# Interleaving the input norm with the gated convolution in a hybrid encoder block on eight cores

## The chip, the cores and the metric

One Trainium2 chip, eight cores. Each core computes one batch element of 4096 positions on its own; the cores do not exchange data. The metric is the time of the slowest core in device microseconds.

## The reference, cut to what matters

```python
h = rms_norm(x, g_mix_pre)                      # stage 1a
u = h @ w_mix_in                                # (4096 x 1024) @ (1024 x 3072)
b_gate, c_gate, h_in = split(u[..., :1536], 3)  # stage 1b
y = b_gate * dwconv3(c_gate * h_in, conv_w)
y_conv = rms_norm(y in 8 groups of 64, g_conv_out)
y_att = diff_attention(u[..., 1536:], ...)      # stage 2, 4 heads
x = x + rms_norm(concat(y_conv, y_att) @ w_mix_out, g_mix_post)   # stage 3
f = conv_glu_ffn(rms_norm(x, g_ffn_pre), ...)
x = x + rms_norm(f, g_ffn_post)
```

`dwconv3` is a centred convolution of width 3 over positions, one filter for each channel.

## The kernel before

Channels lie on partitions and positions along the free dimension. The host hands over x transposed. The program is a list of operations for each of five engines; a small scheduler (`Sched`) derives the semaphore waits from the resources that an operation reads and writes. Every engine executes its operations in the order in which they were added. A DMA resource is complete when all DMAs added so far under its key have landed. `S.barrier()` makes every engine wait for the last operation of all the others and for all DMAs.

At the start the GpSimd queue issues eight DMAs that convert `w_in` from float32 to bfloat16 into the scratch tensor `win_s` (line 346), while SP loads `par` and `cb`.

Stage 1a (lines 381 to 396) normalises x in eight chunks of 512 positions. For each chunk SP loads `xt` (2 MB, two buffers), ScalarE squares eight tiles into `sqb` (line 386), TensorE sums them over channels with eight matmuls against `ones_d` into bank 6 or 7 (line 389), ScalarE makes the reciprocal root with Ln and Exp (`rstd_from`, lines 369 and 371), and VectorE writes eight tiles of `hT` in bfloat16 (line 393). All eight squares of a chunk are one resource, so the first of its matmuls waits for the last square. Then comes a barrier.

Stage 1b (lines 411 to 487) loads the convolution part of `win_s` into `wc` with three DMAs of 1 MB (line 415), and then runs 36 iterations: 9 windows of up to 512 columns (510 new ones each, the ninth has 18 columns) times 4 channel groups. One iteration i is three pieces:

- `p1b_mm(i)`: 24 matmuls into three banks, 0 to 2 or 3 to 5 by the parity of i (line 440)
- `p1b_chain(i)`: ScalarE copies a bank to `hsb` (451); VectorE makes `chb` (452), three operations on `zb` (454, 456, 459) and `yb` (462); ScalarE squares to `ysq` (464); TensorE sums that over groups of 64 channels in one matmul, here the "stat matmul", into bank 6 or 7 (466)
- `p1b_final(i)`: ScalarE's Ln and Exp of the stat bank, and VectorE's write of `yconv` (476)

The order written out by hand before is `mm(i+1)`, `chain(i)`, `final(i-1)`. Window w needs chunks w-1 and w of `hT`. After stage 1b there is a barrier, then SP loads the first attention weights `wq` (line 526) and GpSimd starts the casts of `w_out`, `w_up` and `w_down` (from line 645).

In SBUF, `yconv`, `yatt` and `hT` stand one after another, and the buffers of stage 1a and those of stage 1b share the region behind `hT` (from `OFF_T`); that is why there is a barrier between the two.

Of the kernel before, what the change touches and what calls it, by code (L numbers as in the profile page):

```python
# [22 lines left out]
PE, ACT, DVE, POOL, SP = "tensor", "scalar", "vector", "gpsimd", "sync"  # L23
# [264 lines left out]
def build_program(stop_after=None, n_heads=4):  # L288
    nc = bass.Bass("TRN2", target_bir_lowering=False)
# [19 lines left out]
    S = Sched(nc)  # L309
    A = SBAlloc(nc)  # L310
# [6 lines left out]
    sm = A.alloc("sm", [128, 16], F32)  # L317
    lt = A.alloc("lt", [128, 128], F32)
    yconv = A.alloc("yconv", [128, 4, S_LEN + 2], BF16)
    yatt = A.alloc("yatt", [128, 4, S_LEN + 2], BF16)  # L320
    OFF_H = A.off
    hT = A.alloc("hT", [128, 8, S_LEN + 2], BF16)
# [22 lines left out]
    for k in range(8):  # L345
# [11 lines left out]
          reads=[R_sm], writes=[R_sm])  # L357
    S.add(DVE, lambda e: e.tensor_scalar(sm[:, 1:2], par[:, P_GSUB:P_GSUB + 1], 1.0 - LAMBDA_INIT, None, op0=ALU.mult),
          reads=[R_par, R_sm], writes=[R_sm])
    for buf, nk, rr in ((hT, 8, R_hpad), (yconv, 4, R_ypad), (yatt, 4, R_ypad)):  # L360
        S.add(POOL, lambda e, buf=buf: e.memset(buf[:, :, 0:1], 0.0), writes=[rr])
        S.add(POOL, lambda e, buf=buf: e.memset(buf[:, :, S_LEN + 1:S_LEN + 2], 0.0), writes=[rr])

# [3 lines left out]
    def rstd_from(bank, ncols, eps, msb, R_msb):  # L367
        ecol = sm[:, 6:7] if eps == 1e-6 else sm[:, 7:8]
        S.add(ACT, lambda e: e.activation(msb[:, 0:ncols], ps[bank][:, 0:ncols], AF.Ln, bias=ecol, scale=1.0),
              reads=[R_ps[bank], R_sm], writes=[R_msb])  # L370
        S.add(ACT, lambda e: e.activation(msb[:, 0:ncols], msb[:, 0:ncols], AF.Exp, scale=-0.5),
              reads=[R_msb], writes=[R_msb])
# [5 lines left out]
    R_xt = [Res("xt0"), Res("xt1")]  # L378
    R_sqb = [Res("sqb0"), Res("sqb1")]
    R_msb = [Res("msb0"), Res("msb1")]  # L380
    for c in range(NCH):
        b = c % 2
        S.add(SP, lambda e, c=c, b=b: e.dma_start(out=xt[b][:, :, :], in_=xT3[:, :, c * 512:(c + 1) * 512]),
              writes=[R_xt[b]], dma_key=f"xt{b}")
        for k in range(8):
            S.add(ACT, lambda e, b=b, k=k: e.activation(sqb[b][:, k, :], xt[b][:, k, :], AF.Square),
                  reads=[R_xt[b]], writes=[R_sqb[b]])
        for k in range(8):
            S.add(PE, lambda e, b=b, k=k: e.matmul(ps[6 + b][:, :], ones_d, sqb[b][:, k, :], start=(k == 0), stop=(k == 7)),
                  reads=[R_sqb[b], R_cb], writes=[R_ps[6 + b]])  # L390
        rstd_from(6 + b, 512, 1e-6, msb[b], R_msb[b])
        for k in range(8):
            S.add(DVE, lambda e, b=b, k=k, c=c: e.scalar_tensor_tensor(
                hT[:, k, 1 + c * 512:1 + (c + 1) * 512], xt[b][:, k, :], pcol(P_GPRE + k), msb[b][:, :],
                op0=ALU.mult, op1=ALU.mult),
                reads=[R_xt[b], R_msb[b], R_par], writes=[R_h[c]])
    if stop_after == "p1a":
        S.finish(); S.emit(); return nc
    S.barrier()

    def win(w):
        c0 = OWN * w
# [14 lines left out]
    NB1 = 2  # L417
    hsb = [A.alloc(f"hsb{i}", [128, 512], F32) for i in range(NB1)]
    chb = [A.alloc(f"chb{i}", [128, 512], F32) for i in range(NB1)]
    zb = [A.alloc(f"zb{i}", [128, 512], F32) for i in range(NB1)]  # L420
    yb = [A.alloc(f"yb{i}", [128, 512], F32) for i in range(NB1)]
    ysq = [A.alloc(f"ysq{i}", [128, 512], BF16) for i in range(NB1)]
# [10 lines left out]
    def p1b_mm(i):  # L433
        w, fc = its[i]
        c0, n = win(w)
        hres = [R_h[c] for c in chunks_of(c0, n)] + [R_hpad]
        for g in range(3):
            bank = (i % 2) * 3 + g
            for k in range(8):
                S.add(PE, lambda e, bank=bank, g=g, k=k, fc=fc, c0=c0, n=n: e.matmul(  # L440
                    ps[bank][:, 0:n], wc[:, k, g * 512 + fc * 128:g * 512 + (fc + 1) * 128], hT[:, k, c0:c0 + n],
                    start=(k == 0), stop=(k == 7)),
                    reads=[R_wc] + hres, writes=[R_ps[bank]])

    def p1b_chain(i):
        w, fc = its[i]
        c0, n = win(w)
        b = i % NB1
        bB, bC, bH = (i % 2) * 3, (i % 2) * 3 + 1, (i % 2) * 3 + 2
        m = n - 2  # L450
        S.add(ACT, lambda e: e.activation(hsb[b][:, 0:n], ps[bH][:, 0:n], AF.Copy), reads=[R_ps[bH]], writes=[R_hsb[b]])
        S.add(DVE, lambda e: e.tensor_tensor(chb[b][:, 0:n], ps[bC][:, 0:n], hsb[b][:, 0:n], op=ALU.mult),
              reads=[R_ps[bC], R_hsb[b]], writes=[R_chb[b]])
        S.add(DVE, lambda e: e.tensor_scalar(zb[b][:, 0:m], chb[b][:, 1:n - 1], pcol(P_CW + fc * 3 + 1), None, op0=ALU.mult),
              reads=[R_chb[b], R_par], writes=[R_zb[b]])
        S.add(DVE, lambda e: e.scalar_tensor_tensor(zb[b][:, 0:m], chb[b][:, 0:m], pcol(P_CW + fc * 3 + 0), zb[b][:, 0:m],
                                                     op0=ALU.mult, op1=ALU.add),
              reads=[R_chb[b], R_zb[b], R_par], writes=[R_zb[b]])
        S.add(DVE, lambda e: e.scalar_tensor_tensor(zb[b][:, 0:m], chb[b][:, 2:n], pcol(P_CW + fc * 3 + 2), zb[b][:, 0:m],
                                                    op0=ALU.mult, op1=ALU.add),  # L460
              reads=[R_chb[b], R_zb[b], R_par], writes=[R_zb[b]])
        S.add(DVE, lambda e: e.tensor_tensor(yb[b][:, 0:m], ps[bB][:, 1:n - 1], zb[b][:, 0:m], op=ALU.mult),
              reads=[R_ps[bB], R_zb[b]], writes=[R_yb[b]])
        S.add(ACT, lambda e: e.activation(ysq[b][:, 0:m], yb[b][:, 0:m], AF.Square), reads=[R_yb[b]], writes=[R_ysq[b]])
        sb_ = 6 + (i % 2)
        S.add(PE, lambda e: e.matmul(ps[sb_][:, 0:m], blk64, ysq[b][:, 0:m], start=True, stop=True),
              reads=[R_ysq[b], R_cb], writes=[R_ps[sb_]])

    def p1b_final(i):
        w, fc = its[i]  # L470
        c0, n = win(w)
        b = i % NB1
        m = n - 2
        rstd_from(6 + (i % 2), m, 1e-6, rb[b], R_rb[b])
        yres = [R_yc[fc][c] for c in chunks_of(c0 + 1, m)]
        S.add(DVE, lambda e: e.scalar_tensor_tensor(yconv[:, fc, c0 + 1:c0 + 1 + m], yb[b][:, 0:m], pcol(P_GCONV + fc),
                                                    rb[b][:, 0:m], op0=ALU.mult, op1=ALU.mult),
              reads=[R_yb[b], R_rb[b], R_par], writes=yres)

    p1b_mm(0)  # L480
    for i in range(len(its)):
        if i + 1 < len(its):
            p1b_mm(i + 1)
        p1b_chain(i)
        if i > 0:
            p1b_final(i - 1)
    p1b_final(len(its) - 1)
    if stop_after == "p1b":
        S.finish(); S.emit(); return nc
    S.barrier()  # L490

    A.off = OFF_T
    kT = [A.alloc(f"kT{m}", [128, S_LEN], BF16) for m in range(2)]
# [418 lines left out]
```

How the kernel before makes its waits and increments, by code:

```python
            def run(e, eng):  # L142
                for o in self.ops[e]:
                    for d in o.waits:
                        if d.dkey is not None:
                            eng.wait_ge(dsems[d.dkey], d.dcnt)
                        else:
                            ep = (d.gcount - 1) // EPOCH
                            eng.wait_ge(esems[d.eng][ep], d.gcount - ep * EPOCH)
                        self.n_waits += 1
                    if o.fn is None:
                        continue
                    ins = o.fn(eng)
                    if o.dkey is not None:
                        ins.then_inc(dsems[o.dkey], 16)
                    elif o.signal:
                        ep = (o.gcount - 1) // EPOCH
                        ins.then_inc(esems[e][ep], 1)
```

The softmax here doesn't subtract the row's maximum and nothing guards it: scores larger than these inputs give would overflow.

## Time and profile before

| | us |
|---|---|
| runs before | 4407.89 and 4046.59 (median 4227.24) |
| profiled execution, whole | 4009.44 |
| profiled execution, span of the slowest core | 4007.9 |
| all eight cores, span | 3971.3 to 4007.9 |
| TensorE busy | 3040.2 (76%) |
| ScalarE busy | 1989.1 (50%) |
| VectorE busy | 1585.9 (40%) |
| GpSimd busy | 455.8 (11%) |

The two dies are alike (median spans 3991.3 and 3991.7 us). The profile is of core 1. Times in the timeline count from the start of its span. A granted clock of 1.00 means 2.4 GHz for TensorE, 0.50 means 1.2 GHz. In rows of the timeline the length given is that of all instructions of the row together, and instructions of one engine can overlap by some tenths of a microsecond, so starts are the safer thing to subtract. Shares of busy time are averages over stages; for this change the stretch from 0 to about 420 us counts.

### The profile page before, as it was taken

How to read it: one execution, taken by the hardware profiler on the slowest of the kernel's cores; microseconds unless marked ns; L12 is line 12 of the kernel's file. 1: busy time of each engine (PE TensorE's matmuls, PEld its weight loads, DVE VectorE, ACT ScalarE, POOL GpSimd, SP SyncE). 2: the span in 40 equal slices, each digit the busy share in tenths (PEclk: the TensorE clock that was granted, in tenths of full speed). 3: DMA queues.
4: the chain of work that ended last, by engine and by line, in shares of the span. 5: the costliest groups of instructions: out<-in, count | busy, mean ns of one | idle time of the engine just before them, and what ended most of it. 6: DMA issues, size and time to landing. Idle time of an engine off the chain costs nothing.

```text
span 4007.9 us, 55681 instructions; the slowest of 8 cores (3971.3 to 4007.9 us)
## 1 busy us (share of the span) xinstructions
PE 3040.2 (76%) x14860; PEld 1358.8 (34%) x14860; DVE 1585.9 (40%) x1969; ACT 1989.1 (50%) x3268; POOL 455.8 (11%) x400
## 2 busy tenths in 40 slices
PE   1387788888888888889788877786869696958662
PEld 0133433434333343334433333332323242423232
DVE  2366123222322132232322226473737465565642
ACT  2233466765666756667576654251515153433422
POOL 0000000000000000000000002231323223232220
PEclk7599889988889988899898988988889797979785
DMA  8300562000000000000000004555545363544557
GB/s 166 101 1 1 88 92 36 1 9 3 1 2 1 10 2 1 1 1 3 1 2 1 1 11 117 120 119 124 115 101 123 96 144 100 129 106 110 129 118 166
DMA packets 669852, 245.90 MB, mean 61 GB/s; under 512 B 632624, under 2 KB 648112, under 8 KB 668464
## 3 DMA queue, kind: packets, MB, share of 16 engines
q1 hardware_dynamic: 662928, 216.65, 23.1%
q0 software_dynamic: 6624, 25.69, 4.6%
q8 instruction: 134, 2.20, 0.2%
q14 instruction: 166, 1.36, 0.1%
HBM read 251.22 MB, written 42.47 MB: 73 GB/s over the span
## 4 chain that ended last, share of the span: by engine, by line
PE 61%; DVE 19%; DMA 9%; issue 5%; ACT 5%; POOL 1%; DVEq 0%; SPq 0%; ACTq 0%; POOLq 0%
PE ps L804 16%; PE ps L619 10%; PE ps L594 10%; PE ps L621 10%; PE ps L845 5%; DVE zcp L631 5%; DMA wd<-wdn_s 3%; DMA yT<-mixsb 3%; PE ps L747 2%; DMA xt<-xT 2%; DVE mixsb L861 2%; DVE xw L771 2%; PE ps L575 2%; PE ps L538 1%; PE ps L551 1%
## 5 line engine op out<-in xcount | busy, mean ns | idle before, releaser
L613 ACT ACTIVATE pT<-ps 128x512 bf16<-128x512 f32 x2048 | 1212.0, 597 | 331.7 <-PE ps L594 219.3
L619 PE MATMUL ps<-pT,vt 128*128 128x512 bf16 x2048 | 808.2, 395 | 61.5 <-ACT pT L613 61.3
L621 PE MATMUL ps<-pT,cb 128*128 128x512 bf16 x2048 | 804.3, 393 | 12.4 <-DVE zcp L627 12.4
L594 PE MATMUL ps<-qA,kT 72*128 72x512 bf16 (+1 forms) x1344 | 457.8, 356 | 14.4 <-DVE qB L581 14.4
L594 PE MATMUL ps<-qB,kT 72*128 72x512 bf16 (+3 forms) x1088 | 395.1, 363 | 19.6 <-DVE qB L581 19.6
L804 PE MATMUL ps<-h,wg 128*128 128x512 bf16 (+1 forms) x1584 | 363.8, 365 | 51.5 <-DVE h L781 21.2
L804 PE MATMUL ps<-h,wu 128*128 128x512 bf16 (+1 forms) x1584 | 352.3, 365 | 16.3 <-ACT g L812 4.8
L845 PE MATMUL ps<-at,wd 128*128 128x510 bf16 (+1 forms) x1584 | 317.6, 355 | 41.1 <-DMA wd<-wdn_s 34.7
L579 DVE CAST qA<-ps 64x512 bf16<-64x512 f32 x64 | 44.0, 688 | 702.7 <-PE ps L575 701.7
L619 PEld LDWEIGHTS ps<-pT,vt 128*128 128x128 bf16 x2048 | 206.3, 101 | 324.4 <-issue 136.3
L822 POOL TENSOR_TENSOR at<-sg,u 128x510 bf16<-128x510 f32 (+1 forms) x198 | 228.1, 1152 | 556.1 <-PE ps L804 274.8
L621 PEld LDWEIGHTS ps<-pT,cb 128*128 128x128 bf16 x2048 | 205.5, 100 | 249.3 <-issue 53.9
L626 DVE COPY ocp<-ps 128x512 f32<-128x512 f32 x64 | 43.9, 686 | 568.2 <-PE ps L619 410.4
L747 PE MATMUL ps<-yconv,wo 128*128 128x512 bf16 (+1 forms) x288 | 78.7, 400 | 215.0 <-DVE mixsb L752 197.3
L812 ACT ACTIVATE u<-ps,par 128x510 f32<-128x510 f32 (+1 forms) x198 | 144.8, 731 | 181.7 <-PE ps L804 180.5
L804 PEld LDWEIGHTS ps<-h,wg 128*128 128x128 bf16 x1584 | 145.5, 99 | 243.8 <-issue 86.0
L845 PEld LDWEIGHTS ps<-at,wd 128*128 128x128 bf16 x1584 | 142.0, 98 | 215.4 <-issue 60.7
L631 DVE RECIPROCAL zcp<-zcp 128x512 f32<-128x512 f32 x64 | 214.0, 3344 | 0.0
L804 PEld LDWEIGHTS ps<-h,wu 128*128 128x128 bf16 x1584 | 147.0, 100 | 191.0 <-issue 32.1
L732 POOL MEMSET xw<- 128x8 f32 x1 | 0.1, 112 | 1742.0 <-DVE yatt L640 1742.0
L852 ACT ACTIVATE sq<-mixsb 128x510 bf16<-128x510 f32 (+1 forms) x72 | 41.9, 582 | 314.4 <-DVE mixsb L850 314.4
L812 ACT ACTIVATE g<-ps,par 128x510 f32<-128x510 f32 (+1 forms) x198 | 144.4, 729 | 106.8 <-PE ps L804 105.9
(97 smaller groups left out, 3164.0 us busy)
## 6 DMA issues: line engine op xcount, KB each, us to landing
wg<-wup_s SPq DMA_DIRECT2D x198, 256.0 KB, 4.0
wu<-wup_s SPq DMA_DIRECT2D x198, 256.0 KB, 4.0
wd<-wdn_s SPq DMA_DIRECT2D x72, 704.0 KB, 5.2
xt<-xT SPq DMA_DIRECT2D x8, 2048.0 KB, 21.1
yT<-mixsb SPq DMA_DIRECT2D x8, 2040.0 KB, 13.1
xw<-xT SPq DMA_DIRECT2D x7, 2048.0 KB, 16.4
wup_s<-w_up POOLq DMA_DIRECT2D x8, 1408.0 KB, 13.0
win_s<-w_in POOLq DMA_DIRECT2D x8, 768.0 KB, 12.8
```

The source lines that it names most:

```text
L575: S.add(PE, lambda e, k=k: e.matmul(ps[GB][:, :], wq[wb][:, k, 0:128], hT[:, k, 1 + qc * 512:1 + (qc + 1) * 512], start=(k == 0), stop=(k ...
L594: S.add(PE, lambda e: e.matmul(ps[bank][:, lo:hi], lhs, qt[0:72, lo:hi], start=start, stop=stop), reads=rd, writes=[R_ps[bank]])
L613: S.add(ACT, lambda e: e.activation(pT[pb][:, :], ps[bank][:, :], AF.Exp, scale=0.125), reads=[R_ps[bank]], writes=[R_pT[pb]])
L619: S.add(PE, lambda e: e.matmul(ps[OB[m]][:, :], vt[:, kb * 128:(kb + 1) * 128], pT[pb][:, :], start=(kb == 0), stop=(kb == 31)), reads=[R_ ...
L621: S.add(PE, lambda e: e.matmul(ps[ZB[m]][:, :], ones1, pT[pb][:, :], start=(kb == 0), stop=(kb == 31)), reads=[R_cb, R_pT[pb]], writes=[R_ ...
L631: S.add(DVE, lambda e, m=m: e.reciprocal(zcp[m][:, :], zcp[m][:, :]), reads=[R_zcp[m]], writes=[R_zcp[m]])
L747: S.add(PE, lambda e, bank=bank, k=k, m=m, src=src, c0=c0, n=n: e.matmul(ps[bank][:, 0:n], wo[:, k, m * 128:(m + 1) * 128], src[:, k % 4, ...
L771: S.add(DVE, lambda e, m=m, n=n: e.scalar_tensor_tensor(xw[:, m, 0:n], mixsb[:, m, 0:n], pcol(P_GPOST + m), xw[:, m, 0:n], op0=ALU.mult, o ...
L804: S.add(PE, lambda e, bank=bank, wt=wt, k=k: e.matmul(ps[bank][:, 0:n], wt[:, k, :], h2[:, k, 0:n], start=(k == 0), stop=(k == 7)), reads= ...
L812: S.add(ACT, lambda e, bank=bank, dst=dst, cidx=cidx: e.activation(dst[:, 0:m_], ps[bank][:, 1:n - 1], AF.Identity, bias=pcol(P_FB + cidx) ...
L822: S.add(POOL, lambda e: e.tensor_tensor(at[:, j, 0:m_], sg[b2][:, 0:m_], u0[b2][:, 0:m_], op=ALU.mult), reads=[R_sg[b2], R_u0[b2]], writes ...
L845: S.add(PE, lambda e, bank=bank, b=b, j=j: e.matmul(ps[bank][:, 0:m_], wd[b][:, j, :], at[:, j, 0:m_], start=(j == 0), stop=(j == 21)), re ...
```

## The change

The loop of stage 1a becomes a function `p1a(c)`, and the barrier behind it goes. The buffers `wc`, `hsb` and `chb` move into the region of `yatt`, which is not written before the attention stage, and `zb`, `yb`, `ysq` and `rb` are placed behind the buffers of stage 1a. The zeroing of `yatt`'s two pad columns moves behind the barrier after stage 1b. The `wc` loads are now added before the first x load. Stage 1a sums into bank 7 alone, stage 1b's stat matmul into bank 6 alone, and an iteration's order becomes `mm(i+1)`, `final(i-1)`, `chain(i)`. The written order is then chunk 0, chunk 1, iterations 0 to 3, chunk 2, iterations 4 to 7, and so on to chunk 7, iterations 24 to 27, and the last eight iterations.

```diff
--- before.py
+++ after.py
@@ -317,6 +317,7 @@
     sm = A.alloc("sm", [128, 16], F32)
     lt = A.alloc("lt", [128, 128], F32)
     yconv = A.alloc("yconv", [128, 4, S_LEN + 2], BF16)
+    OFF_YA = A.off
     yatt = A.alloc("yatt", [128, 4, S_LEN + 2], BF16)
     OFF_H = A.off
     hT = A.alloc("hT", [128, 8, S_LEN + 2], BF16)
@@ -357,7 +358,7 @@
           reads=[R_sm], writes=[R_sm])
     S.add(DVE, lambda e: e.tensor_scalar(sm[:, 1:2], par[:, P_GSUB:P_GSUB + 1], 1.0 - LAMBDA_INIT, None, op0=ALU.mult),
           reads=[R_par, R_sm], writes=[R_sm])
-    for buf, nk, rr in ((hT, 8, R_hpad), (yconv, 4, R_ypad), (yatt, 4, R_ypad)):
+    for buf, nk, rr in ((hT, 8, R_hpad), (yconv, 4, R_ypad)):
         S.add(POOL, lambda e, buf=buf: e.memset(buf[:, :, 0:1], 0.0), writes=[rr])
         S.add(POOL, lambda e, buf=buf: e.memset(buf[:, :, S_LEN + 1:S_LEN + 2], 0.0), writes=[rr])
 
@@ -378,7 +379,7 @@
     R_xt = [Res("xt0"), Res("xt1")]
     R_sqb = [Res("sqb0"), Res("sqb1")]
     R_msb = [Res("msb0"), Res("msb1")]
-    for c in range(NCH):
+    def p1a(c):
         b = c % 2
         S.add(SP, lambda e, c=c, b=b: e.dma_start(out=xt[b][:, :, :], in_=xT3[:, :, c * 512:(c + 1) * 512]),
               writes=[R_xt[b]], dma_key=f"xt{b}")
@@ -386,17 +387,14 @@
             S.add(ACT, lambda e, b=b, k=k: e.activation(sqb[b][:, k, :], xt[b][:, k, :], AF.Square),
                   reads=[R_xt[b]], writes=[R_sqb[b]])
         for k in range(8):
-            S.add(PE, lambda e, b=b, k=k: e.matmul(ps[6 + b][:, :], ones_d, sqb[b][:, k, :], start=(k == 0), stop=(k == 7)),
-                  reads=[R_sqb[b], R_cb], writes=[R_ps[6 + b]])
-        rstd_from(6 + b, 512, 1e-6, msb[b], R_msb[b])
+            S.add(PE, lambda e, b=b, k=k: e.matmul(ps[7][:, :], ones_d, sqb[b][:, k, :], start=(k == 0), stop=(k == 7)),
+                  reads=[R_sqb[b], R_cb], writes=[R_ps[7]])
+        rstd_from(7, 512, 1e-6, msb[b], R_msb[b])
         for k in range(8):
             S.add(DVE, lambda e, b=b, k=k, c=c: e.scalar_tensor_tensor(
                 hT[:, k, 1 + c * 512:1 + (c + 1) * 512], xt[b][:, k, :], pcol(P_GPRE + k), msb[b][:, :],
                 op0=ALU.mult, op1=ALU.mult),
                 reads=[R_xt[b], R_msb[b], R_par], writes=[R_h[c]])
-    if stop_after == "p1a":
-        S.finish(); S.emit(); return nc
-    S.barrier()
 
     def win(w):
         c0 = OWN * w
@@ -408,7 +406,8 @@
         t1 = min(c0 + n - 2, S_LEN - 1)
         return list(range(t0 // 512, t1 // 512 + 1))
 
-    A.off = OFF_T
+    off_p1a_end = A.off
+    A.off = OFF_YA
     wc = A.alloc("wc", [128, 8, 1536], BF16)
     R_wc = Res("wc")
     for i in range(3):
@@ -417,6 +416,8 @@
     NB1 = 2
     hsb = [A.alloc(f"hsb{i}", [128, 512], F32) for i in range(NB1)]
     chb = [A.alloc(f"chb{i}", [128, 512], F32) for i in range(NB1)]
+    assert A.off <= OFF_H
+    A.off = off_p1a_end
     zb = [A.alloc(f"zb{i}", [128, 512], F32) for i in range(NB1)]
     yb = [A.alloc(f"yb{i}", [128, 512], F32) for i in range(NB1)]
     ysq = [A.alloc(f"ysq{i}", [128, 512], BF16) for i in range(NB1)]
@@ -462,7 +463,7 @@
         S.add(DVE, lambda e: e.tensor_tensor(yb[b][:, 0:m], ps[bB][:, 1:n - 1], zb[b][:, 0:m], op=ALU.mult),
               reads=[R_ps[bB], R_zb[b]], writes=[R_yb[b]])
         S.add(ACT, lambda e: e.activation(ysq[b][:, 0:m], yb[b][:, 0:m], AF.Square), reads=[R_yb[b]], writes=[R_ysq[b]])
-        sb_ = 6 + (i % 2)
+        sb_ = 6
         S.add(PE, lambda e: e.matmul(ps[sb_][:, 0:m], blk64, ysq[b][:, 0:m], start=True, stop=True),
               reads=[R_ysq[b], R_cb], writes=[R_ps[sb_]])
 
@@ -471,23 +472,34 @@
         c0, n = win(w)
         b = i % NB1
         m = n - 2
-        rstd_from(6 + (i % 2), m, 1e-6, rb[b], R_rb[b])
+        rstd_from(6, m, 1e-6, rb[b], R_rb[b])
         yres = [R_yc[fc][c] for c in chunks_of(c0 + 1, m)]
         S.add(DVE, lambda e: e.scalar_tensor_tensor(yconv[:, fc, c0 + 1:c0 + 1 + m], yb[b][:, 0:m], pcol(P_GCONV + fc),
                                                     rb[b][:, 0:m], op0=ALU.mult, op1=ALU.mult),
               reads=[R_yb[b], R_rb[b], R_par], writes=yres)
 
-    p1b_mm(0)
-    for i in range(len(its)):
+    def p1b_iter(i):
+        if i == 0:
+            p1b_mm(0)
         if i + 1 < len(its):
             p1b_mm(i + 1)
-        p1b_chain(i)
         if i > 0:
             p1b_final(i - 1)
+        p1b_chain(i)
+
+    p1a(0)
+    for c in range(1, NCH):
+        p1a(c)
+        for i in range(4 * (c - 1), 4 * c):
+            p1b_iter(i)
+    for i in range(4 * (NCH - 1), len(its)):
+        p1b_iter(i)
     p1b_final(len(its) - 1)
     if stop_after == "p1b":
         S.finish(); S.emit(); return nc
     S.barrier()
+    S.add(POOL, lambda e: e.memset(yatt[:, :, 0:1], 0.0), writes=[R_ypad])
+    S.add(POOL, lambda e: e.memset(yatt[:, :, S_LEN + 1:S_LEN + 2], 0.0), writes=[R_ypad])
 
     A.off = OFF_T
     kT = [A.alloc(f"kT{m}", [128, S_LEN], BF16) for m in range(2)]
```

## Rows read from the trace of the kernel before

**Rows 1.** The page's head: span, instructions and the cores' spread.

```profile
span 4007.9 us, 55681 instructions; the slowest of 8 cores (3971.3 to 4007.9 us)
```

**Rows 2.** Timeline, GpSimd's casts of w_in: start, length, engine, line, operation [idle before].

```profile
1.53 0.69 POOL L346 DMA_DIRECT2D win_s<-w_in  x1 [0.83 <-POOLq L289]
...
34.85 0.52 POOL L346 DMA_DIRECT2D win_s<-w_in  x1 [19.43 <-DMA win_s<-w_in]
43.62 0.52 POOL L346 DMA_DIRECT2D win_s<-w_in  x1 [8.25 <-DMA win_s<-w_in]
51.94 0.52 POOL L346 DMA_DIRECT2D win_s<-w_in  x1 [7.80 <-DMA win_s<-w_in]
```

**Rows 3.** The page's DMA issues: count, KB each, median us to landing.

```profile
win_s<-w_in POOLq DMA_DIRECT2D x8, 768.0 KB, 12.8
wup_s<-w_up POOLq DMA_DIRECT2D x8, 1408.0 KB, 13.0
```

**Rows 4.** The chain that ended last: start, length, what it was spent on.

```profile
1.97 26.35 DMA xt<-xT
...
126.42 9.84 DMA xt<-xT
...
166.44 5.47 DMA wc<-win_s
```

**Rows 5.** Timeline of stage 1a: one chunk and the start of the next.

```profile
108.13 5.68 ACT L386 ACTIVATE sqb<-xt 128x512 bf16<-128x512 f32 x8 [16.58 <-DMA xt<-xT]
113.95 3.57 PE L389 MATMUL ps<-sqb,cb 128*128 128x512 bf16 x8 [24.34 <-ACT sqb L386]
118.05 0.69 ACT L369 ACTIVATE msb<-ps,sm 128x512 f32<-128x512 f32 x1 [4.25 <-PE ps L389]
...
119.37 5.66 ACT L386 ACTIVATE sqb<-xt 128x512 bf16<-128x512 f32 x8
119.57 6.77 DVE L393 SCALAR_TENSOR_TENSOR hT<-xt,par,msb 128x512 bf16<-128x512 f32 x8 [21.15 <-ACT msb L371]
...
130.80 6.77 DVE L393 SCALAR_TENSOR_TENSOR hT<-xt,par,msb 128x512 bf16<-128x512 f32 x8 [4.46 <-ACT msb L371]
```

**Rows 6.** Timeline, start of stage 1b: first matmuls and first ysq.

```profile
183.07 11.79 PE L440 MATMUL ps<-hT,wc 128*128 128x512 bf16 x48 [25.82 <-DMA wc<-win_s]
...
194.36 0.63 ACT L464 ACTIVATE ysq<-yb 128x510 bf16<-128x510 f32 x1 [3.98 <-DVE yb L462]
```

**Rows 7.** Timeline of stage 1b: one iteration, from ysq to ysq.

```profile
305.62 0.63 ACT L464 ACTIVATE ysq<-yb 128x510 bf16<-128x510 f32 x1 [4.16 <-DVE yb L462]
306.15 0.67 ACT L369 ACTIVATE rb<-ps,sm 128x510 f32<-128x510 f32 x1
...
306.39 0.38 PE L466 MATMUL ps<-ysq,cb 128*128 128x510 bf16 x1 [1.02 <-ACT ysq L464]
...
306.60 5.34 PE L440 MATMUL ps<-hT,wc 128*128 128x512 bf16 x24
...
307.64 0.75 DVE L476 SCALAR_TENSOR_TENSOR yconv<-yb,par,rb 128x510 bf16<-128x510 f32 x1 [2.12 <-ACT rb L371]
308.31 0.69 DVE L452 TENSOR_TENSOR chb<-ps,hsb 128x512 f32<-128x512 f32 x1
...
312.19 0.63 ACT L464 ACTIVATE ysq<-yb 128x510 bf16<-128x510 f32 x1 [4.16 <-DVE yb L462]
```

**Rows 8.** Busy time by stretch: us, engines' busy us (instructions), granted clock, DMA share, GB/s.

```profile
200.00:300.00 100.00, 84.04 (x380) 36.47 (x378) 60.41 (x90) 35.25 (x62) 0.00 (x0) 1.00 0.00 1
...
384.00:388.00 4.00, 2.99 (x14) 1.25 (x13) 1.77 (x4) 2.32 (x4) 0.00 (x0) 1.00 0.02 4
```

**Rows 9.** Timeline, end of stage 1b and start of the attention stage.

```profile
398.58 0.63 ACT L464 ACTIVATE ysq<-yb 128x510 bf16<-128x510 f32 x1 [4.51 <-DVE yb L462]
...
399.35 0.58 PE L466 MATMUL ps<-ysq,cb 128*128 128x510 bf16 x1 [5.96 <-ACT ysq L464]
...
413.42 4.35 SPq L526 DMA_DIRECT2D wq<-win_s  x2
```

## Prediction

> **What bounds the kernel now.** The change touches only what runs before the attention stage, so the page gives the scale and the timeline gives the rest. The page's head [rows 1] says 4007.9 us on the slowest core; the profiled execution took 4009.44 us in all. Stage 1a (norm of x) and stage 1b (gated convolution) end at 413.42, where the queue SP issues the first weight load of the attention stage [rows 9]. About 10% of the kernel is open to the change.
>
> I then read the chain that ended last, to see what stage 1a waits for [rows 4]: it begins with 26.35 us for the first x chunk, and a later chunk, loaded when nothing else moved, took 9.84. The GpSimd queue converts w_in to bfloat16 in the same time [rows 2]: its eight casts are issued one at a time as the last one lands. Stage 1a is bound by transfers, then the barrier, then three wc loads from 166.44 on, and the first convolution matmul starts at 183.07 [rows 4, 6].
>
> Stage 1b I read from the timeline of one iteration [rows 7]. The square ysq starts at 305.62 and the next one at 312.19, a period of 6.57 us. TensorE has 24 matmuls in 5.34 us plus one stat matmul and waits 1.01 to 1.02 us for ysq. So the loop is not TensorE's: ysq, then Ln and Exp of the iteration before, hsb, then five VectorE operations, then ysq again, through two in-order queues. VectorE is busy 60 us of 100 and ScalarE 35 [rows 8]: neither is full. The bound is the order and latency of a chain, and what is put into this chain is paid in full.
>
> **The change, part by part.**
>
> *SP order.* The wc loads are now added before the x loads. They wait until win_s is complete, that is for all eight casts, and on SP the eight x loads stand behind that wait. Stage 1a can't start at 1.97 + 26.35 = 28.3 any more [rows 4]; it starts after casts, wc and x(0) in a row. Casts: with both x buffers full, issues stand at 34.85, 43.62 and 51.94 [rows 2], so 8.55 us each, the second a bit disturbed. Eight from 1.53: 69.9 us. Bounds: the median landing beside x loads is 12.8 us, which gives 103.9; scaling the 1408 KB casts of 13.0 us by size (768/1408) gives 7.1 each and 58.3 [rows 2, 3]. I take 69.9, because no x load competes now. wc then takes 183.07 - 166.44 = 16.6, so 86.5; x(0) takes 9.84, so 96.4 [rows 4, 6]. The queue may overlap the two, a gain of at most those 9.84.
>
> *Start of the convolution.* From the first square of a chunk to its first hT operation it is 119.57 - 108.13 = 11.44 us, then 6.77 for the eight; the next chunk's hT follows 130.80 - 119.57 = 11.23 after the first's [rows 5]. So hT(0) starts at 107.8, hT(1) at 119.1 and ends at 125.8. chb(0) stands behind hT(1) on VectorE. TensorE has then had its 24 matmuls (after the stat matmuls of chunk 1, about 117; at 0.446 us each, the slow rate of rows 5, it would be 127.7, which is 1.9 later and a bound). From chb to ysq it is 312.19 - 308.31 = 3.88 [rows 7], so ysq(0) starts at 129.8 against 194.36 [rows 6]. **Gain 64.6 us.** The removed barrier itself is inside it.
>
> *One stat bank, final before chain.* Before, ScalarE went from ysq(i) to Ln(i-1) in 0.53 us, whose stat matmul was long done. Now final(i) follows ysq(i) directly, and Ln(i) needs stat(i), which needs ysq(i). ysq to stat start is 306.39 - 305.62 = 0.77, the stat matmul 0.38 [rows 7], and the handoff to ScalarE between 0.1 and 0.53 (117.52 to 118.05 in rows 5); I take 0.16, as that case was a cold group of eight. Ln starts 1.31 after ysq and not 0.53: +0.78. yconv keeps its place, between two chains. Period 7.35. 31 full intervals: **+24.2 us**. The four short iterations and the last final wait the same way: **+3**. What the extra bank would have hidden is thus exposed each time. Behind the waiting Ln(i) on ScalarE stands hsb(i+1), and all of VectorE's chain waits for that.
>
> *Insertion of a chunk.* Chunks 2 to 7 are put between iterations, six times. ScalarE: ysq(i), eight squares, Ln and Exp of the chunk, and only then Ln(i), Exp(i), hsb(i+1). The first stat matmul of the chunk waits for the last square. VectorE: eight hT, then yconv(i), then chb(i+1). From ysq to ysq: 0.53 until the squares start, 11.44 to the first hT, 6.77 for the eight, 0.09 and 0.67 over yconv to chb (308.31 - 307.64), 3.88 to ysq: 23.38, less the usual 7.35 gives 16.0. Six: **+96 us**. Its x load is hidden: x(c) was issued as chunk c-2 was finished, over 40 us before, and needs 9.84 [rows 4]. In the 16.0 the stat matmuls run at 1.2 GHz (3.57 us for eight, rows 5). With the clock up they would take 8 x 0.2225 = 1.8 (5.34 / 24, rows 7), and the insertion 14.2, so 85. TensorE is idle over 5 us before them; after 5.96 us of idle the stat matmul took 0.58 instead of 0.38 [rows 9], the slow level. I take 16.0.
>
> The Trainium skill's page "TensorE: Matmul & The Clock Gate", section "HAM oscillation — how this bites in real kernels", says that bursts parted by long waits each start cold. The trace agrees (0.58 against 0.38). By the page the insertions cost the 96, without it 85.
>
> After an insertion TensorE has waited some 7 us again, and the next 24 matmuls start slow. They need 5.34 to 24 x 0.446 = 10.7, and have about 7 before the chain waits: 0 to 3.7 each. The 48 first matmuls of stage 1b took 11.79 together, 1.1 over two warm groups [rows 6, 7], near the low end, so I take 0.5: **+3**.
>
> *Pads of yatt.* Two memsets on GpSimd go behind the second barrier, before the casts for w_out. They are of the same 0.1 us kind as those at the start and nobody waits for them until stage 3. 0.
>
> **Sum.** -64.6 + 24.2 + 3 + 96 + 3 = +61.6. On the profiled execution's 4009.44 that is **4071 us**, 1.5% slower. The runs shown before stand at 4046.59 and 4407.89, median 4227.24; this sum is against the profiled one, 37 below the lower of them, and that 37 goes into the upper end of the range.
>
> **Rivals.**
>
> *The insertions are hidden (not slower).* VectorE is idle 40 us of 100 and ScalarE 65 [rows 8]. Should a chunk's work fall into those gaps, the 96 and the 3 go: 61.6 - 99 = -37, 3972 us. It decides from an insertion under 16.0 - 61.6/6 = 5.7 us. Against it: both engines take their instructions in the written order, the chunk's stand in one block, and the idle time in rows 7 is waiting inside the chain. Chance 0.08.
>
> *The casts stay slow.* Eight at 12.8 us instead of 8.55 start all 34 us later: +96, 4105 us, 2.4% slower. For: all eight cores cast at once, and par and cb loads are there. Against: 34.85 to 51.94 in rows 2. Chance 0.10.
>
> *TensorE's clock stays down.* If it fell to 1.2 GHz for all of stage 1b, 24 matmuls take 10.7 and with the stat matmul the period is 11.1 and not 7.35. 32 times 3.75 is 120 more: 4191 us, 4.5% slower. For: the wait per period grows from 1.0 to 1.8 us and there are six long ones. Against: in 384 to 388 TensorE was busy 2.99 of 4 us, with granted clock 1.00 [rows 8]; that is 75%, and the new period has 5.72/7.35 = 78%. Chance 0.10.
> The same page on the clock gate, section "A second HAM failure mode: psum-queue depth-cycling", says that short idles between groups that cycle through PSUM banks let the clock swing. The rows of stage 1b don't bear it out so far, since they show such groups at 1.00.
>
> *The forecast.* Chance 0.72. Its own range: casts at 7.1 (-11.6), x(0) overlapping wc (-9.8), warm insertions (-11) on the one side; on the other the handoff at 0.53 (+12), cold starts at 2 us more each (+9 of the bound's 19), the late mm(0) (+1.9). They don't fall together: 4045 to 4093.
>
> **How the numbers follow.** Left out of the range are the hidden insertions (0.08) and the slow clock (0.10). It reaches down to 4036, just under the forecast's own range, and up to 4147, which holds the slow casts' 4105 with the 37 us of the runs' other base. About 2% is what a measurement of this kernel can tell from no change, 80 us. Faster by that much would need a gain of over 80 where 64.6 is all that is moved: 0.02. Slower by that much: the slow clock's 0.10, half of the slow casts' 0.10, and 0.03 for several upper bounds in the forecast: 0.18. Within: 0.80.
>
> **What would show it.** Right: in the timeline the first square at about 96; the GpSimd casts 8 to 9 us apart; first convolution matmul near 117; Ln after ysq by 1.3 and a period of 7.35; six gaps of about 23.4 between two ysq; the first wq load near 475. Wrong: x loads that land before wc; a period that stays at 6.57; gaps under 10 us; matmul groups of 10 us in stage 1b; or a stage after 413 that changes its length, since nothing of the change reaches it.

## The result and the profile after

The kernel takes 1.0113 times the kernel before, with a 95% interval of 1.0088 to 1.0139. Six of the sixteen runs of the kernel before lie together at 4012.91 to 4020.53 us, and on their middle, 4017, that is 45 us more. The medians over all runs, 4066.07 after and 4107.18 before, point the other way, because in some executions, the profiled one of e1_x_first among them, the cores of one die or of both show a lower TensorE clock, and every ratio here leaves those out.

| | before | after |
|---|---|---|
| profiled span, slowest core | 4007.9 | 4060.6 (+52.7) |
| mean span of the eight cores | 3991.0 | 4046.5 (+55.5) |
| first ysq | 194.36 | 133.08 (-61.3) |
| last full window's ysq (the 32nd) | 398.58 | 454.38 (+55.8) |
| first wq load, the end of stage 1b | 413.42 | 470.65 (+57.2) |
| first ysq, mean of eight cores | 193.1 | 126.9 (-66.2) |
| first wq load, mean of eight cores | 412.1 | 464.9 (+52.7) |
| from there to the end, mean of eight cores | 3578.9 | 3581.7 |

The profile before is of core 1 and the one after of core 2, each the slowest of its execution, and in the start the cores of one execution differ: in the changed kernel the first ysq lies between 120.97 and 133.08, in step with the first wc load (65.16 to 74.16). Core 2 is the last of the eight, so -61.3 and +57.2 compare two different cores. On the mean of all eight, and likewise on core 1 alone (194.36 to 128.12, and 413.42 to 466.07), the convolution starts 66 us earlier and ends 53 us later. What follows it takes 3579 us before and 3582 after.

The head of the page after, beside [rows 1]:

```profile
span 4060.6 us, 55617 instructions; the slowest of 8 cores (4030.4 to 4060.6 us)
```

The timeline of its start (start, length, engine, line, operation, idle before and who ended it). It answers [rows 2, 5, 6]:

```profile
13.44 0.52 POOL L347 DMA_DIRECT2D win_s<-w_in  x1 [11.19 <-DMA win_s<-w_in]
...
66.96 0.52 POOL L347 DMA_DIRECT2D win_s<-w_in  x1 [6.88 <-DMA win_s<-w_in]
...
74.16 11.65 SPq L414 DMA_DIRECT2D wc<-win_s  x3
...
101.11 5.68 ACT L387 ACTIVATE sqb<-xt 128x512 bf16<-128x512 f32 x8 [93.72 <-DMA xt<-xT]
...
112.12 6.76 DVE L394 SCALAR_TENSOR_TENSOR hT<-xt,par,msb 128x512 bf16<-128x512 f32 x8 [103.81 <-ACT msb L372]
...
122.52 6.76 DVE L394 SCALAR_TENSOR_TENSOR hT<-xt,par,msb 128x512 bf16<-128x512 f32 x8 [3.63 <-ACT msb L372]
...
129.20 0.68 DVE L453 TENSOR_TENSOR chb<-ps,hsb 128x512 f32<-128x512 f32 x1
...
133.08 0.63 ACT L465 ACTIVATE ysq<-yb 128x510 bf16<-128x510 f32 x1 [6.30 <-DVE yb L463]
```

GpSimd's last cast is issued at 66.96, and SP issues the first wc load when it has landed, at 74.16. Only then come the x loads, and ScalarE has idled 93.72 us when the first square starts at 101.11. VectorE's chain for the first iteration (`chb` at 129.20) stands behind the second chunk's hT (122.52 to 129.28).

One iteration without a chunk, beside [rows 7]:

```profile
147.73 0.63 ACT L465 ACTIVATE ysq<-yb 128x510 bf16<-128x510 f32 x1 [4.16 <-DVE yb L463]
...
148.50 0.38 PE L467 MATMUL ps<-ysq,cb 128*128 128x510 bf16 x1 [1.74 <-ACT ysq L465]
...
148.98 0.69 ACT L370 ACTIVATE rb<-ps,sm 128x510 f32<-128x510 f32 x1 [0.62 <-PE ps L467]
...
150.49 0.75 DVE L477 SCALAR_TENSOR_TENSOR yconv<-yb,par,rb 128x510 bf16<-128x510 f32 x1 [2.85 <-ACT rb L372]
151.15 0.68 DVE L453 TENSOR_TENSOR chb<-ps,hsb 128x512 f32<-128x512 f32 x1
...
155.03 0.63 ACT L465 ACTIVATE ysq<-yb 128x510 bf16<-128x510 f32 x1 [4.16 <-DVE yb L463]
```

Ln starts 1.25 us after ysq and not 0.53, and is now released by the stat matmul of the same iteration: it waits 0.62 us for it. The period is 155.03 - 147.73 = 7.30.

The first insertion begins with that ysq at 155.03 and ends with the one at 177.74, 22.71 us later:

```profile
161.36 3.55 PE L390 MATMUL ps<-sqb,cb 128*128 128x512 bf16 x8 [5.19 <-ACT sqb L387]
...
165.01 0.69 ACT L370 ACTIVATE msb<-ps,sm 128x512 f32<-128x512 f32 x1 [3.79 <-PE ps L390]
...
166.53 6.76 DVE L394 SCALAR_TENSOR_TENSOR hT<-xt,par,msb 128x512 bf16<-128x512 f32 x8 [11.59 <-ACT msb L372]
...
173.20 0.75 DVE L477 SCALAR_TENSOR_TENSOR yconv<-yb,par,rb 128x510 bf16<-128x510 f32 x1
...
173.86 0.69 DVE L453 TENSOR_TENSOR chb<-ps,hsb 128x512 f32<-128x512 f32 x1
...
177.74 0.63 ACT L465 ACTIVATE ysq<-yb 128x510 bf16<-128x510 f32 x1 [9.54 <-DVE yb L463]
...
178.51 0.58 PE L467 MATMUL ps<-ysq,cb 128*128 128x510 bf16 x1 [8.41 <-ACT ysq L465]
...
178.89 6.80 PE L441 MATMUL ps<-hT,wc 128*128 128x512 bf16 x24
```

The eight stat matmuls run slow (3.55), wait for eight squares, and end just ahead of the chunk's Ln at 165.01. hT fills VectorE from 166.53 to 173.29, and only then come `yconv` and `chb`. TensorE has idled 8.41 us before the stat matmul at 178.51, which takes 0.58, and the 24 matmuls behind it take 6.80 and not 5.34.

The end of the stage, beside [rows 9]:

```profile
454.38 0.63 ACT L465 ACTIVATE ysq<-yb 128x510 bf16<-128x510 f32 x1 [4.16 <-DVE yb L463]
...
470.65 8.64 SPq L538 DMA_DIRECT2D wq<-win_s  x4
```

And its busy time by stretch (us; PE, PEld, DVE, ACT, POOL busy; granted clock; DMA share; GB/s), beside [rows 8]:

```profile
200.00:300.00 100.00, 59.58 (x224) 23.84 (x225) 44.11 (x64) 37.05 (x61) 0.00 (x0) 0.80 0.13 43
300.00:400.00 100.00, 61.58 (x242) 24.97 (x240) 51.42 (x74) 34.66 (x57) 0.00 (x0) 0.86 0.06 21
```

TensorE is busy 60 us of 100 where it was 84, and VectorE 44 to 51 where it was 60. ScalarE stays at 35 to 37. The interleaving brought no engine closer to full.

### The profile page after: what moved, and what is told of

Same layout as the page of the kernel before. It is cut to its first block, busy times and chain, and to the rows that moved or that the text cites. A ratio compares the mean times of both kernels' runs of the same rounds, so it can differ in the third digit from the quotient of the medians.

```text
span 4060.6 us, 55617 instructions; the slowest of 8 cores (4030.4 to 4060.6 us)
## 1 busy us (share of the span) xinstructions
PE 3045.3 (75%) x14860; PEld 1360.1 (33%) x14860; DVE 1585.4 (39%) x1969; ACT 1991.3 (49%) x3268; POOL 455.7 (11%) x400
## 3 DMA queue, kind: packets, MB, share of 16 engines
q1 hardware_dynamic: 662928, 216.65, 22.8%
q0 software_dynamic: 6624, 25.69, 4.4%
## 4 chain that ended last, share of the span: by engine, by line
PE 61%; DVE 18%; DMA 9%; ACT 6%; issue 5%; POOL 1%; DVEq 0%; SPq 0%; ACTq 0%; POOLq 0%
PE ps L816 16%; PE ps L631 10%; PE ps L606 10%; PE ps L633 10%; PE ps L857 6%; DVE zcp L643 5%; DMA wd<-wdn_s 3%; DMA yT<-mixsb 3%; PE ps L759 2%; DVE mixsb L873 2%; DVE xw L783 2%; DMA win_s<-w_in 2%; PE ps L587 2%; PE ps L563 1%; PE ps L550 1%
## 5 line engine op out<-in xcount | busy, mean ns | idle before, releaser
L834 POOL TENSOR_TENSOR at<-sg,u 128x510 bf16<-128x510 f32 (+1 forms) x198 | 228.1, 1152 | 553.9 <-PE ps L816 263.6
L606 PEld LDWEIGHTS ps<-qA,kT 72*128 72x128 bf16 x1344 | 136.9, 102 | 171.4 <-issue 57.4
```

The lines of the kernel that those rows point to most:

```text
L606: S.add(PE, lambda e: e.matmul(ps[bank][:, lo:hi], lhs, qt[0:72, lo:hi], start=start, stop=stop), reads=rd, writes=[R_ps[bank]])
L834: S.add(POOL, lambda e: e.tensor_tensor(at[:, j, 0:m_], sg[b2][:, 0:m_], u0[b2][:, 0:m_], op=ALU.mult), reads=[R_sg[b2], R_u0[b2]], writes ...
```

## The experiments

Each kernel changes some lines of one of the two; the diffs here are shortened. The ysq to ysq intervals are from the timeline of all 36 iterations of the profiled core. A "plain" interval is one of the first 31 without an inserted chunk. Each ratio is to runs of the kernel before made beside that experiment.

The stage in numbers (us). Since the profiled core is not the same one everywhere, a difference of a few us in a start is read from the mean:

| | first ysq, profiled core | mean of eight | end of stage 1b, profiled core | mean of eight |
|---|---|---|---|---|
| before | 194.36 | 193.1 | 413.42 | 412.1 |
| after | 133.08 | 126.9 | 470.65 | 464.9 |
| e2_order_only | 198.54 | 195.7 | 441.61 | 438.7 |
| e3_stat_last | 132.80 | 130.1 | 457.70 | 455.8 |
| e1_x_first | 117.92 | 113.7 | 455.60 | 453.7 |
| e5_squares_early | 127.73 | 122.1 | 395.99 | 391.4 |
| e4_spread | 116.90 | 114.7 | 335.10 | 332.9 |
| e6_half_cast | 104.59 | 98.4 | 323.04 | 316.7 |

The whole times say less than the stage. The rest of the kernel behind it took 3579 us in the profile before (mean of eight cores), 3582 after, and 3588 to 3595 in the profiles of e2 to e6, although none of the edits reaches it; why is open. So the argument goes by the stage.

### One edit of the kernel before: the order inside an iteration

```diff
-        p1b_chain(i)
         if i > 0:
             p1b_final(i - 1)
+        p1b_chain(i)
```

> The kernel before with one edit: final(i-1) ahead of chain(i), both stat banks kept, nothing overlapped. Theory (the longer period comes from the order, in which Ln waits for the stat matmul of the same ysq): period 7.29 instead of 6.57 us, 31 x 0.72 + 3 = 25 us more, ratio 1.006. Rival (the longer period comes from having a single bank for the stat matmul): period 6.57, ratio 1.000.

Measured: ratio 1.0064 (1.004 to 1.0089). Every plain interval is 7.30 or 7.31 us, but for two of 7.58 and 7.65. Its timeline:

```profile
301.05 0.63 ACT L464 ACTIVATE ysq<-yb 128x510 bf16<-128x510 f32 x1 [4.16 <-DVE yb L462]
...
301.82 0.38 PE L466 MATMUL ps<-ysq,cb 128*128 128x510 bf16 x1 [1.75 <-ACT ysq L464]
...
302.29 0.69 ACT L369 ACTIVATE rb<-ps,sm 128x510 f32<-128x510 f32 x1 [0.62 <-PE ps L466]
```

Ln comes 1.24 us after ysq, with two banks as with one. The longer period is the order's; a single bank is not needed for it. Stage 1b ends at 441.61, 28 us later than before (27 on the mean of the cores); 4 of these (3 on the mean) are a later start, which this edit does not explain.

### One edit of the changed kernel: stat matmul last

```diff
-        if i > 0:
-            p1b_final(i - 1)
-        p1b_chain(i)
+        p1b_chain(i)          # without its stat matmul
+        if i > 0:
+            p1b_final(i - 1)
+        p1b_stat(i)           # still bank 6
```

> The changed kernel with one edit: iteration order mm(i+1), chain(i) without its stat matmul, final(i-1), stat matmul(i), still in one bank. Theory (order): the period returns to 6.57 with one bank, since the stat matmul waits for an Ln that is done 0.6 us after ysq and TensorE has 1.0 to spare; an interval with a chunk in it grows from 22.8 to about 24, as Ln and Exp of final(i-1) now stand ahead of the squares. 25 plain intervals x -0.72, six x +0.9, tail -3: 16 us less than the changed kernel, ratio to before 1.0075. Rival (bank): period stays at 7.2 to 7.4, ratio 1.011.

Measured: ratio 1.010 (1.0066 to 1.0134); stage 1b ends at 457.70, 13 us ahead of the changed kernel. Most plain intervals are 6.56 or 6.57, the six insertions 23.36 to 23.73. On the mean of the cores the stage starts 3.2 us later and ends 9.1 sooner; from first ysq to end it is 12.3 us shorter.

```profile
145.81 0.38 PE L472 MATMUL ps<-ysq,cb 128*128 128x510 bf16 x1 [1.01 <-ACT rb L370]
...
151.03 0.63 ACT L465 ACTIVATE ysq<-yb 128x510 bf16<-128x510 f32 x1 [4.16 <-DVE yb L463]
...
152.86 5.66 ACT L387 ACTIVATE sqb<-xt 128x512 bf16<-128x512 f32 x8
...
163.84 6.76 DVE L394 SCALAR_TENSOR_TENSOR hT<-xt,par,msb 128x512 bf16<-128x512 f32 x8 [10.04 <-ACT msb L372]
...
174.39 0.63 ACT L465 ACTIVATE ysq<-yb 128x510 bf16<-128x510 f32 x1 [10.17 <-DVE yb L463]
```

With a single bank the stat matmul (145.81) starts as the Ln ahead of it is done, and the period is that of before. The 16 us expected became 12 to 13: the second interval after an insertion takes 7.1 to 7.8, since at the shorter period TensorE has not caught up from its slow start: after the first insertion hsb waits for its matmuls until 183.48, where its place in the period would be 182.8. The gain in the stage is seen; in the whole time its interval overlaps the changed kernel's.

### One edit of the changed kernel: x ahead of wc

```diff
+    p1a_load(0)
+    p1a_load(1)
     for i in range(3):    # wc
...
     def p1a(c):
-        S.add(SP, ... dma_start(xt[b], x chunk c))
+        if c >= 2:
+            p1a_load(c)
```

> The changed kernel with one edit: the loads of x(0) and x(1) are added ahead of the wc loads, the rest stays. Theory (stage 1a waits behind the casts only because SP's order puts x behind the wc wait): hT(1) is finished before 60 us; the casts lose some 10 us to the two x loads (last issue near 77, not 66.96), wc lands near 101, the first convolution matmul near 101 and not 120.75, so the first ysq near 112.5 instead of 133.1: 20 us less than the changed kernel, ratio to the kernel before 1.006. Rival (the casts lose to x what the start gains, since both are bound by bytes): first ysq within 5 us of 133, ratio 1.010 to 1.012.

Measured: ratio 1.009 (1.0064 to 1.0117). Only the part of its profile up to the end of stage 1b is used, and there the profiled core has the intervals of the changed kernel: plain ones of 7.30, insertions of 22.67 to 23.11. First ysq at 117.92, 15.2 us ahead of the changed kernel, end of the stage 455.60 (-15.1); on the mean of the cores 13.2 and 11.1.

```profile
40.91 6.76 DVE L402 SCALAR_TENSOR_TENSOR hT<-xt,par,msb 128x512 bf16<-128x512 f32 x8 [32.81 <-ACT msb L372]
...
51.70 6.76 DVE L402 SCALAR_TENSOR_TENSOR hT<-xt,par,msb 128x512 bf16<-128x512 f32 x8 [4.03 <-ACT msb L372]
...
79.08 0.52 POOL L347 DMA_DIRECT2D win_s<-w_in  x1 [7.25 <-DMA win_s<-w_in]
...
86.52 11.63 SPq L422 DMA_DIRECT2D wc<-win_s  x3
...
106.57 11.84 PE L449 MATMUL ps<-hT,wc 128*128 128x512 bf16 x48 [56.48 <-DMA wc<-win_s]
```

hT(1) is finished at 58.46. The casts lost 12 us, where some 10 were expected (last issue 79.08, wc from 86.52). From the first wc issue to the first matmul it is 20.1 us and not the 16.6 of before. The next two x loads are issued right behind wc, from 99.06, and would slow it; that this is the reason was not tested. So the order of SP cost 13 to 15 us, not the 20 expected. TensorE's first group now waits for wc, and wc for the casts.

### One part of a chunk moved: squares early

An edit of the changed kernel again. Four squares and four stat matmuls of a chunk go into each of two earlier iterations, the chunk's Ln and Exp into a third; the eight hT stay one block. Each square got a resource of its own, so that matmul k waits for square k. `put(act_fill, i, f)` adds f on ScalarE behind hsb of iteration i, `dve_fill` on VectorE behind yb, `pe_fill` on TensorE behind the stat matmul. The x load of a chunk is added ahead of its first four squares.

```diff
+        put(act_fill, E - 3, p1a_sq(c, 0..3));  put(pe_fill, E - 3, p1a_mm(c, 0..3))
+        put(act_fill, E - 2, p1a_sq(c, 4..7));  put(pe_fill, E - 2, p1a_mm(c, 4..7))
+        put(act_fill, E - 1, rstd_from(7, ...))          # E = 4 * (c - 1)
...
+        if i % 4 == 0 and 4 <= i < 28:
+            p1a_ht(i // 4 + 1, range(8))
         p1b_iter(i)
```

> The changed kernel with one part of a chunk moved: for chunks 2 to 7, four squares and their four stat matmuls go into each of two earlier iterations, behind hsb and behind the stat matmul, and Ln and Exp behind hsb in a third; the eight hT operations stay in one block between two iterations. SP order and iteration order stay. Theory (an insertion costs its longest waiting path through both queues): VectorE's block starts when yb ends, no longer 11.4 us after the squares; an interval with a block in it is 6.8 + 0.8 + 3.9 = 11.4 us instead of 22.8, the plain ones stay at 7.3, six times 11.4 less: stage 1b ends near 402 instead of 470, 68 us less than the changed kernel, ratio to before 0.994. Rival (the chunk costs its work wherever it stands): ScalarE's 5.7 + 1.3 us come back in the three iterations that took them in, the sum saved is under 30 us, ratio 1.004 or more.

Measured: ratio 0.9891 (0.9787 to 0.9995); stage 1b ends at 395.99, 75 us ahead of the changed kernel. The six intervals with a block are 11.02 to 11.39. Those of the iterations that took the squares stay at 7.30, or 7.50 right behind a block, as in the changed kernel; four others are of 7.54 to 8.02, where the changed kernel has two such. On the mean of the cores the stage ends at 391.4, 73 us ahead.

```profile
149.45 6.76 DVE L404 SCALAR_TENSOR_TENSOR hT<-xt,par,msb 128x512 bf16<-128x512 f32 x8
149.63 0.63 ACT L485 ACTIVATE ysq<-yb 128x510 bf16<-128x510 f32 x1 [2.86 <-DVE yb L481]
...
156.13 0.74 DVE L497 SCALAR_TENSOR_TENSOR yconv<-yb,par,rb 128x510 bf16<-128x510 f32 x1
...
160.66 0.63 ACT L485 ACTIVATE ysq<-yb 128x510 bf16<-128x510 f32 x1 [7.89 <-DVE yb L481]
```

hT starts when yb has ended, at 149.45, and `yconv` comes at 156.13 right behind it. The work of a chunk is the same as in the changed kernel, but for 1.4 us (last section), and of its price above a plain interval, 15.5 us, three quarters are gone: 11.0 and not 22.8. The 3.7 left are the block on VectorE. Also unlike what was expected, the start came 5 us sooner (first ysq at 127.73), which the last section takes up.

### All three terms taken away

x(0) and x(1) first, stat matmul last, squares early, and the block of eight hT cut into pairs behind yb in four iterations. Shown is only what is new beside the three kernels above.

```diff
+        put(act_fill, B - 6, p1a_sq(c, 0..3)) ; put(act_fill, B - 5, p1a_sq(c, 4..7))
+        put(act_fill, B - 4, rstd_from(7, ...))          # B = 4 * c - 1
+        for j in range(4):
+            put(dve_fill, B - 4 + j, p1a_ht(c, [2 * j, 2 * j + 1]))
```

> All three terms taken away: x(0) and x(1) loaded first, stat matmul last, and chunks 2 to 7 cut into pieces that stand where the engines wait: four squares after hsb in two iterations, the chunk's Ln and Exp after hsb in a third, two hT operations after yb in four iterations. Theory (the chunk costs its place in two in-order queues, not its work): no interval between two ysq above 8.5 us, first ysq near 112.5, stage 1b ends near 337 and not 413; 76 us less than before, ratio 0.981. Rival (the work itself does not fit, since ScalarE, VectorE and TensorE are close to full together): intervals with pieces grow by what the pieces take, 12.4 us a chunk on ScalarE and VectorE together, ratio 0.997 to 1.000.

Measured: ratio 0.9784 (0.975 to 0.9817). First ysq at 116.90, the longest of the 31 intervals 6.94, nearly all 6.56 or 6.57, and stage 1b ends at 335.10, 78 us ahead of the kernel before and 136 ahead of the changed one (79 and 132 on the mean of the cores).

```profile
148.33 0.63 ACT L488 ACTIVATE ysq<-yb 128x510 bf16<-128x510 f32 x1 [2.08 <-DVE yb L484]
...
150.64 2.18 ACT L395 ACTIVATE sqb<-xt 128x512 bf16<-128x512 f32 x4
...
154.12 0.69 DVE L484 TENSOR_TENSOR yb<-ps,zb 128x510 f32<-128x510 f32 x1
154.72 1.60 DVE L407 SCALAR_TENSOR_TENSOR hT<-xt,par,msb 128x512 bf16<-128x512 f32 x2
154.90 0.63 ACT L488 ACTIVATE ysq<-yb 128x510 bf16<-128x510 f32 x1 [2.08 <-DVE yb L484]
...
156.93 0.75 DVE L505 SCALAR_TENSOR_TENSOR yconv<-yb,par,rb 128x510 bf16<-128x510 f32 x1 [0.60 <-ACT rb L372]
```

```profile
150.00:250.00 100.00, 90.32 (x403) 39.15 (x410) 82.02 (x121) 55.28 (x99) 0.00 (x0) 1.00 0.25 85
```

The four squares (150.64) stand in ScalarE's wait for yb, the two hT (154.72) in VectorE's wait for Ln and Exp, and the interval is 154.90 - 148.33 = 6.57 as if they weren't there. In the second fence TensorE is busy 90 us of 100 and VectorE 82, at a clock of 1.00. All the work fits. What the changed kernel's insertion took above a plain interval, 22.8 against 7.3, was the order of the queues; the work itself shrank only by the 1.4 us that eight squares lose when they wait for each other (last section), and e5_squares_early has that too.

### Half the casts first

```diff
-        win_s[:, k, :] <- w_in, key "win_s"                  # 8 casts
+        win_s[:, k, 0:1536] <- w_in, key "win_c"             # 8 casts, wc waits for these
+        win_s[:, k, 1536:3072] <- w_in, key "win_s"          # 8 more behind them
```

> e4_spread with one edit: each cast of w_in is cut in two, the eight halves with the convolution's 1536 columns go first, under a key of their own, and the wc loads wait for them alone; the other eight halves follow. Theory (after e4 the start of stage 1b is bound by the casts and by nothing else): the eighth half lands near 50 us instead of 84.6, wc beside the second halves takes some 25 us instead of 20, first ysq near 87 instead of 116.9, 30 us less than e4_spread, ratio to before 0.971. Rival (the start is bound by bytes moved, so that the second halves take from x and wc what the first gain): first ysq above 110, ratio as e4_spread, 0.977 to 0.980.

Measured: ratio 0.975 (0.967 to 0.983), whose interval holds e4_spread's 0.9784; stage 1b ends at 323.04, 12 us sooner than there (16 on the mean of the cores). First ysq at 104.59 (98.4 on the mean). Neither 87 nor above 110.

```profile
32.38 0.52 POOL L348 DMA_DIRECT2D win_s<-w_in  x1 [6.48 <-DMA win_s<-w_in]
...
38.85 0.52 POOL L348 DMA_DIRECT2D win_s<-w_in  x1 [5.95 <-DMA win_s<-w_in]
44.98 0.52 POOL L348 DMA_DIRECT2D win_s<-w_in  x1 [5.62 <-DMA win_s<-w_in]
...
58.76 0.52 POOL L348 DMA_DIRECT2D win_s<-w_in  x1 [5.83 <-DMA win_s<-w_in]
...
65.27 17.25 SPq L437 DMA_DIRECT2D wc<-win_s  x3
...
91.72 13.36 PE L464 MATMUL ps<-hT,wc 128*128 128x512 bf16 x48 [56.59 <-DMA wc<-win_s]
```

wc beside the second halves took 26.4 us (91.72 - 65.27), about as expected. The step that failed is the casts: the eight halves took until 65.27, and not 50. On this core a cast of half the size takes 6.1 to 7.4 us once the x loads are through, where a whole one took 7.2 to 8.2 in the like stretches of the changed kernel and e4_spread. This core is one of the slower ones here: over all eight cores the median is 5.3 us for a half (4.9 to 7.4) against 7.6 for a whole one (7.1 to 9.2). Half the bytes thus save about 30% of a cast's time. What the rest is made of is open: both have as many packets, since the eight additional casts bring 1152 more at the same bytes (queue q0 of the page: 7776 and 6624 packets, 25.69 MB each), and the eight whole casts of the changed kernel have 1152 together.

## Why the prediction was right or wrong

The forecast was 4071 us on the profiled execution's 4009.44, +61.6 us. Its mechanism held at each of its steps. Its base was not the one shown as the kernel's time, and its size was too high.

| term | forecast | measured, core 2 after against core 1 before | why |
|---|---|---|---|
| start of the convolution | -64.6 | -61.3 | casts on core 2 ended at 74.16, not 69.9; the two chunks 1.4 shorter than rows 5 |
| period, 31 intervals | +24.2 | +21.9 (31 x 7.295 - 204.2) | handoff to ScalarE shorter; the 31 intervals before took 204.2, not 31 x 6.57 |
| six insertions | +96 | +92.9 (136.7 - 6 x 7.295) | chunk's path 0.4 to 0.75 shorter each |
| slow starts after them | +3 | +1.2 (7.50 for 7.30, six times) | |
| tail | +3 | +1.4 (16.27 for 14.84) | |
| two isolated longer intervals | 0 | +0.9 | not explained |
| sum | +61.6 | +57.2 | |

*The base, the step that failed.* The last step of the sum puts the +61.6 on the profiled 4009.44, while the kernel's time on record was the median of two runs, 4227.24. Against that median 4071 reads as a gain of 3.7%, and the kernel became 1.1% slower. What the runs showed in its place: of the sixteen of the kernel before that are known now, the six fastest lie together at 4012.91 to 4020.53, beside the profiled 4009.44, and the two that were shown, 4046.59 and 4407.89, lie above them. So the profiled base was sound for the difference, and the median of the two was not. The prediction saw this gap and met it with 37 us at the upper end of its range; neither the lower run's 37 us nor the median's 218 belong to what the change does.

*The size.* +1.5% lies above the measured 0.88 to 1.39%. On the mean of the eight cores the stage's end moved by 52.7 us and not 61.6: the start gained 66.2 (forecast 64.6), the stretch from the first to the 32nd ysq grew by 117.5 (forecast 24.2 + 96 + 3 = 123.2), and the tail by 1.4 (forecast 3). The largest terms mis-sized are the insertion (15.5 above a plain interval, not 16.0) and the period (7.30, not 7.35); but for the two isolated longer intervals every term was off to the same side. The profiled spans of the slowest cores differ by 52.7 too. The ratio gives 45 us. Nearly all of that gap is the profiled execution before: 4009.44 lies 7 us below the middle of the six runs above, 4017, while the one after, 4062.3, lies less than 2 below the median of the twelve runs of its own that the ratio uses, 4063.8.

*SP order.* Right: stage 1a stood behind casts, wc and x in a row. On the mean of the eight cores wc was first issued at 69.4 and the first square at 94.6, against 69.9 and 96.4. The 8.55 us for each cast is luck in part: it was read from the third and fourth cast alone, and in the changed kernel, with no x load beside them, the first cast of each core took 11.4 to 12.6 us and the last ones 7.1 to 8.2. On core 2 four were slow (11.9, 10.1, 9.8 and 10.2), and that core became the slowest.

*One stat bank, final before chain.* The sentence "What the extra bank would have hidden is thus exposed each time" names the wrong cause. It is the order alone: with the order changed and two banks the period is 7.30 (e2_order_only), with one bank and the stat matmul last it is 6.57 (e3_stat_last). The sum had the right number (7.35 against 7.30) under a heading that named both.

*Insertion.* Right in its path: ysq, eight squares, slow stat matmuls, Ln, Exp, eight hT, yconv, chb, ysq. 23.38 against 22.63 to 23.01. The x load was there each time, though that of chunk 2 was issued 37 us ahead (118.97) and not over 40. The rival that these are hidden held nothing in the changed kernel, but e4_spread shows that its premise, idle engines, was true: written in other places the same work costs nothing.

*TensorE's clock.* The rival of a clock that stays down did not come: 24 matmuls took 5.34 in plain iterations with 1.7 us of wait in each. The long waits of an insertion, 5.2 us before its stat matmuls and 7.5 to 8.8 before the stat matmul of the next iteration, did bring it down each time (some 3.5 us for eight, 0.58 for the one), and the granted clock was 0.80 from 200 to 300 [rows 8 had 1.00]. The cold stat matmuls are on the path, the cold groups after them are nearly not, as forecast.
The Trainium skill's page "TensorE: Matmul & The Clock Gate", section "HAM oscillation — how this bites in real kernels", says that bursts parted by long waits start cold each time; this trace agrees, with 3.3 to 3.6 us for the eight stat matmuls at each insertion against 1.02 for four in e4_spread. The same page of the Trainium skill, section "A second HAM failure mode: psum-queue depth-cycling", lets the clock swing where groups that cycle through PSUM banks have short idles between them; that would hold for the plain iterations too, and the trace does not show it (granted clock 1.00 from 425 to 448).

## What to carry to other kernels

Work that is interleaved between iterations of a latency-bound loop was paid in full when it stood as one block in the in-order queues; cut to the size of each engine's own wait and placed in that wait it cost nothing here: 22.8 us for an interval with a chunk in one block, 6.57 for one with a piece of it. Before interleaving, follow the loop's chain around once and look at each reordering for what now waits for its own iteration's result. And a load put ahead of others on a queue takes its wait with it: ask what stands behind that wait.

## What the runs showed of the hardware that was not expected

Eight squares of one chunk took 5.68 us when all wrote one resource, and 4.26 when each had its own (e4_spread, e5_squares_early; the instructions are the same, 512 columns each). In the scheduler a second write to the same resource by the same engine becomes a semaphore wait on that engine's own previous instruction. With it the squares start 0.72 us apart (101.11, 101.83, 102.55), without it 0.53 (101.60, 102.14, 102.66), so that wait is worth 0.19 us for each instruction on ScalarE.

The resources explain the earlier start of e5_squares_early:

```profile
101.60 4.27 ACT L392 ACTIVATE sqb<-xt 128x512 bf16<-128x512 f32 x8 [94.45 <-DMA xt<-xT]
106.75 0.69 ACT L370 ACTIVATE msb<-ps,sm 128x512 f32<-128x512 f32 x1 [0.88 <-PE ps L398]
```

From the first square to Ln it is 5.15 us, and in the changed kernel 9.49 (110.60 - 101.11): 1.4 less for the squares, and 2.9 less because the stat matmuls run beside them and no longer behind the last one. Twice that would be 8.7 us; 5 came through to ysq, as the first hsb then waits for TensorE's first group (until 123.14).

A DMA on GpSimd's queue that converts float32 to bfloat16 from one DRAM tensor to another took 7.1 to 9.2 us for 768 KB written (median 7.6) and 4.9 to 7.4 us for 384 KB (median 5.3), late in the series, with all eight cores at it and no x load beside it. The very first cast of each core in the changed kernel, also without x beside it, took 11.4 to 12.6; why is open.
